# Two experts gathered at once, in a loop of four rounds of 28 steps

## The edit

The loop goes over four pairs of experts, 28 steps each. `sel` holds both experts' columns (256) in the rounded format. The rows of x are normed, multiplied by the gains, and split into high and low once, in the routing; the gather takes both parts (32 matmuls of 256 columns for a pair) into four banks, and their four groups are split from there. The scatter and the transposes of `sel` stand in the loop once for each expert. The routing builds `sel` for the first pair before the gates and the overflow table, and two weight tiles that were split in the routing are split behind it. The table of overflows goes by pairs. Cut to its core:

```diff
-    E, N = N_EXPERTS, MOE_STEPS
-    order = step_order(N)
+    E, N, PAIRS = N_EXPERTS, MOE_STEPS, N_PAIRS
+    STEPS = 2 * N
+    order = step_order(STEPS)
 ...
+        sel = sb("sel", [P, TT, 2 * P], F32R)
         selT = sb("selT", [P, S], F32R)
         slot_gate = sb("slot_gate", [P, 1])
-        xt = sb("x_gained", [P, KC, P])
-        xg = (sb("x_high", [P, KC, P], F32R), sb("x_low", [P, KC, P], F32R))
+        rows = (sb("rows_high", [P, TT, D], F32R), sb("rows_low", [P, TT, D], F32R))
+        xg = (sb("x_high", [P, KC, 2 * P], F32R), sb("x_low", [P, KC, 2 * P], F32R))
 ...
-        def make_sel(dve, G, e, slot_numbers):
-            for t in range(TT):
-                ins = nc.vector.tensor_scalar(sel[:, t, :], slot_numbers, posm[:, t, bass.ds(e, 1)], None, ALU.is_equal)
+        slot_numbers = K.const("slots")
+
+
+        def make_sel(dve, G, pair, slot_numbers):
+            for q in range(2):
+                for t in range(TT):
+                    ins = nc.vector.tensor_scalar(sel[:, t, q * P:(q + 1) * P], slot_numbers, posm[:, t, bass.ds(pair * 2 + q, 1)], None, ALU.is_equal)
             ins.then_inc(G.sel, 1)
 
-        def gather(pe, G, n):
+        GATHERED = (2, 3, 7, 6)
+
+        def gather(pe, G, n, turned):
             pe.wait_ge(G.sel, n + 1)
             pe.wait_ge(K.s_xn, TT)
-            for k in range(KC):
-                for t in range(TT):
-                    last = nc.tensor.matmul(B[2 + k // 4][:, (k % 4) * P:(k % 4 + 1) * P], K.xn[:, t, k * P:(k + 1) * P], sel[:, t, :],
-                                            start=(t == 0), stop=(t == TT - 1))
-                if k % 4 == 3:
-                    last.then_inc(G.gath, 1)
-
-        def gathered_act(act, G, n, groups=(0, 1)):
-            for g in groups:
-                act.wait_ge(G.xt, 2 * n + g + 1)
-                nc.scalar.activation(xg[0][:, 4 * g:4 * g + 4, :], xt[:, 4 * g:4 * g + 4, :], ACT.Copy).then_inc(G.xh, 1)
-
-        def gained_dve(dve, G, n):
-            for g in range(2):
-                dve.wait_ge(G.gath, 2 * n + g + 1)
-                gain = K.gains[:, G_FFN1 + 4 * g:G_FFN1 + 4 * g + 4].unsqueeze(2).broadcast_to([P, 4, P])
-                nc.vector.tensor_tensor(xt[:, 4 * g:4 * g + 4, :], B[2 + g][:].rearrange("p (k n) -> p k n", k=4), gain, ALU.mult).then_inc(G.xt, 1)
+            for g, b in enumerate(GATHERED):
+                if g == 3 and turned is not None:
+                    pe.wait_ge(G.hT, turned)
+                for k in (2 * g, 2 * g + 1):
+                    parts = [(i, t) for t in range(TT) for i in range(2)]
+                    for i, t in parts:
+                        last = nc.tensor.matmul(B[b][:, (k % 2) * 2 * P:(k % 2 + 1) * 2 * P], rows[i][:, t, k * P:(k + 1) * P], sel[:, t, :],
+                                                start=((i, t) == parts[0]), stop=((i, t) == parts[-1]))
+                last.then_inc(G.gath, 1)
+
+        def pair_of(x, g):
+
+            return x[:, 2 * g:2 * g + 2, :].rearrange("p k n -> p (k n)")
+
+        def gathered_act(act, G, n):
+            for g, b in enumerate(GATHERED):
+                act.wait_ge(G.gath, 4 * n + g + 1)
+                nc.scalar.activation(pair_of(xg[0], g), B[b][:], ACT.Copy).then_inc(G.xh, 1)
 
         def gathered_dve(dve, G, n):
-            for g in range(2):
-                dve.wait_ge(G.xh, 2 * n + g + 1)
-                nc.vector.tensor_tensor(xg[1][:, 4 * g:4 * g + 4, :], xt[:, 4 * g:4 * g + 4, :], xg[0][:, 4 * g:4 * g + 4, :].bitcast(F32),
-                                        ALU.subtract).then_inc(G.xg, 1)
+            for g, b in enumerate(GATHERED):
+                dve.wait_ge(G.xh, 4 * n + g + 1)
+                nc.vector.tensor_tensor(pair_of(xg[1], g), B[b][:], pair_of(xg[0], g).bitcast(F32), ALU.subtract).then_inc(G.xg, 1)
 ...
+        def turn_bank(s):
+
+            return B[4][:, 0:S] if s == STEPS - 1 else B[6][:, (s % 2) * S:(s % 2 + 1) * S]
 ...
+            def turn_sel(q):
+                if G.start:
+                    pe.wait_ge(G.add, n * 8 + 4 * q + 4)
+                elif q:
+                    pe.wait_ge(G.add, n * 8 + 4)
+                mine = sel[:, :, q * P:(q + 1) * P].bitcast(F32)
+                transposes(nc, K, B[7], [mine[:, t, :] for t in range(TT)])
+                for t in range(TT):
+                    last = nc.tensor.matmul(B[7][:, S:S + 1], mine[:, t, :], gate[:, t, bass.ds(pair * 2 + q, 1)], start=(t == 0), stop=(t == TT - 1))
+                last.then_inc(G.gps, 1)
+
+            for s in range(STEPS):
+                gate_up(s, 0)
+                if s:
+                    turn(s - 1)
+                gate_up(s, 1)
+                if s == 0:
                     first_step()
-                if c == N - 1:
+                if s == N + 1:
+                    pe.wait_ge(G.hT, n * STEPS + N + 1)
+                    scatter(pe, G, n * 2 + G.start)
+                if s == STEPS - 1:
                     late()
-                    turn(c)
-                if c:
-                    down(c - 1)
-                if c == 2:
-                    if G.start:
-                        pe.wait_ge(G.add, 4 * n + 4)
-                    transposes(nc, K, B[7], [sel[:, t, :] for t in range(TT)])
-                    for t in range(TT):
-                        last = nc.tensor.matmul(B[7][:, S:S + 1], sel[:, t, :], gate[:, t, bass.ds(e, 1)], start=(t == 0), stop=(t == TT - 1))
-                    last.then_inc(G.gps, 1)
-            down(N - 1)
+                    turn(s)
+                if s:
+                    down(s - 1)
+                if s % N == 2:
+                    turn_sel(s // N)
+            down(STEPS - 1)
 ...
+            for s in range(STEPS):
+                if s == N + 1:
+                    finished(0)
+                if s:
+                    turned(s - 1)
+                split(number["guA", s])
+                act.wait_ge(G.stream.used, used("guB", s))
+                if s >= 2:
+                    act.wait_ge(G.hid, n * STEPS + s - 1)
+                nc.scalar.activation(sg[:, s % 2, :], B[4 + s % 2][:, 0:FC], ACT.Silu).then_inc(G.silu, 1)
+                split(number["guB", s])
+                if s == STEPS - 1:
+                    late()
+                    turned(s)
+                if s:
+                    split(number["dn", s - 1])
+            finished(1)
+            split(number["dn", STEPS - 1])
 ...
+            for s in range(STEPS):
+                if s == N + 1:
+                    finished(0)
+                if s:
+                    turned(s - 1)
+                split(number["guA", s])
+                if s == 0:
                     first_step()
-                dve.wait_ge(G.silu, n * N + c + 1)
-                if c >= 2:
-                    dve.wait_ge(G.tp, n * N + c - 1)
-                nc.vector.tensor_tensor(hid[:, c % 2, :], sg[:, c % 2, :], B[4 + c % 2][:, FC:2 * FC], ALU.mult).then_inc(G.hid, 1)
-                if c == N - 1:
-                    gained()
-                    turned(c)
-                split(number["guB", c])
-                if c == N - 1:
-                    gathered()
-                if c:
-                    split(number["dn", c - 1])
-                if c == 2:
-                    dve.wait_ge(G.gps, n + 1)
+                if s == N + 1:
+                    scattered(dve, G, n * 2 + G.start)
+                dve.wait_ge(G.silu, n * STEPS + s + 1)
+                if s >= 2:
+                    dve.wait_ge(G.tp, n * STEPS + s - 1)
+                nc.vector.tensor_tensor(hid[:, s % 2, :], sg[:, s % 2, :], B[4 + s % 2][:, FC:2 * FC], ALU.mult).then_inc(G.hid, 1)
+                split(number["guB", s])
+                if s == STEPS - 1:
+                    late()
+                    turned(s)
+                if s:
+                    split(number["dn", s - 1])
+                if s % N == 2:
+                    dve.wait_ge(G.gps, n * 2 + s // N + 1)
                     nc.vector.tensor_copy(selT[:], B[7][:, 0:S])
                     nc.vector.tensor_copy(slot_gate[:], B[7][:, S:S + 1]).then_inc(G.gst, 1)
+                if s == N + 2:
                     third_step()
 ...
-                gather(pe, G, 0)
-                overflows["PE"] = overflowing(pe, table)
-                with pe.Fori(0, E) as e:
-                    pe_run(pe, G, e, e, lambda: scatter(pe, G, e), lambda: gather(pe, G, e + 1))
+                gather(pe, G, 0, None)
+                overflows["PE"] = overflowing(K, pe, table)
+                with pe.Fori(0, PAIRS) as pair:
+                    pe_run(pe, G, pair, pair, lambda: scatter(pe, G, pair * 2), lambda: gather(pe, G, pair + 1, pair * STEPS + STEPS - 1))
 ...
+                W.prepare(act, "act", first + 1)
                 gathered_act(act, G, 0)
-                overflows["ACT"] = overflowing(act, table)
+                overflows["ACT"] = overflowing(K, act, table)
```

(202 more changed lines are left out.)

80 lines of the change are left out of this document (25 added, 55 removed).

## The program it belongs to

```
x: (1, 256, 1024) float32
first_block:  gated linear attention + SwiGLU, then stick-breaking attention + moe_swiglu, then rms_norm
second_block: two hybrid layers (two attentions each), then rms_norm

def moe_swiglu(h, w_router, w_gate, w_up, w_down):      # h = rms_norm(x, ffn_norm[1]), 256 x 1024
    logits = (h @ w_router).astype(jnp.float32)         # 8 experts
    top_val, top_idx = lax.top_k(logits, 2)
    top_w = jax.nn.softmax(top_val, axis=-1)
    gates = jnp.sum(one_hot(top_idx, 8) * top_w[..., None], axis=-2)
    out = jnp.zeros_like(h)
    for e in range(8):                                  # w_gate[e], w_up[e]: 1024 x 3584, w_down[e]: 3584 x 1024
        y = (jax.nn.silu(h @ w_gate[e]) * (h @ w_up[e])) @ w_down[e]
        out = out + gates[..., e:e + 1] * y
    return out
```

## Baseline

| | before |
|---|---|
| median of 3 runs | 2237.14 us (2236.25 to 2237.37) |
| profiled execution: time, span | 2235.25 us, 2233.4 us |
| granted TensorE clock, mean | 0.983 |
| TensorE matmul busy | 2144.1 us (96%) |
| VectorE busy | 1656.2 us (74%) |
| ScalarE busy | 1420.6 us (64%) |
| chain that ended last: TensorE, VectorE, ScalarE | 89%, 5%, 3% |

### Profiler output for the unedited kernel

The page is one execution under the profiler, slowest core; times in us unless marked ns, Lnnn a source line. Parts: engine busy times, 40 slices in busy tenths (PEclk is TensorE's granted clock), DMA queues, the critical chain, the costliest instruction groups (busy, mean ns, idle before and its releaser), DMA issues.

```text
span 2233.4 us, 28951 instructions
## 1 busy us (share of the span) xinstructions
PE 2144.1 (96%) x10130; PEld 1757.3 (79%) x10131; DVE 1656.2 (74%) x2388; ACT 1420.6 (64%) x2017; POOL 25.5 (1%) x28
## 2 busy tenths in 40 slices
PE   7889999879999999999999999999999999999998
PEld 6668887668888888888888888877788777787876
DVE  5555556558999999999999999995655776565765
ACT  5444446547777777777777777775446655445663
POOL 0000000000000000000000000000110000020000
PEclk9989999889999999999999999999999999999999
DMA  8225554147989899999989898973433444534342
GB/s 320 97 105 183 185 187 169 57 170 281 372 330 375 333 371 345 359 357 348 373 330 376 335 368 331 375 274 139 169 132 133 150 151 170 185 141 146 137 147 94
DMA packets 77157, 536.07 MB, mean 240 GB/s; under 512 B 10624, under 2 KB 10880, under 8 KB 12304
## 3 DMA queue, kind: packets, MB, share of 16 engines
q1 hardware_dynamic: 77072, 534.96, 63.7%
HBM read 533.88 MB, written 1.05 MB: 240 GB/s over the span
## 4 chain that ended last, share of the span: by engine, by line
PE 89%; DVE 5%; ACT 3%; issue 2%; DMA 0%; ACTq 0%; SPq 0%; DVEq 0%
PE bank L219 26%; PE bank L221 26%; PE bank L220 26%; PE bank L727 4%; PE bank L1442 2%; ACT w_high L189 1%; PE bank L2055 1%; DVE w_low L195 1%; PE bank L2054 1%; DVE h L1477 1%; DVE w_low L198 1%; DMA ring<-in_gla_in_tiles 0%; ACT w_high L190 0%; PE bank L2099 0%; PE bank L2100 0%
## 5 line engine op out<-in xcount | busy, mean ns | idle before, releaser
L219 PE MATMUL bank<-w_high,xT_high 128*128 128x512 f32 x1072 | 429.8, 401 | 17.3 <-DVE w_low L195 6.6
L195 DVE TENSOR_TENSOR w_low<-ring,w_high 128x1024 fp32r<-128x1024 f32 x232 | 285.4, 1230 | 209.5 <-ACT w_high L189 206.4
L221 PE MATMUL bank<-w_high,xT_low 128*128 128x512 f32 x1072 | 421.2, 393 | 0.0
L220 PE MATMUL bank<-w_low,xT_high 128*128 128x512 f32 x1072 | 421.0, 393 | 0.0
L189 ACT ACTIVATE w_high<-ring 128x1024 fp32r<-128x1024 f32 x232 | 245.3, 1057 | 248.8 <-PE bank L221 234.2
L219 PE MATMUL bank<-w_high,moe_x_high 128*128 128x512 f32 x896 | 358.8, 400 | 2.2 <-DVE moe_x_low L1461 2.2
L221 PE MATMUL bank<-w_high,moe_x_low 128*128 128x512 f32 x896 | 350.3, 391 | 0.0
L220 PE MATMUL bank<-w_low,moe_x_high 128*128 128x512 f32 x896 | 349.5, 390 | 0.0
L198 DVE TENSOR_TENSOR w_low<-ring,w_high 128x1024 fp32r<-128x1024 f32 x232 | 284.7, 1227 | 0.0
L219 PEld LDWEIGHTS bank<-w_high,xT_high 128*128 128x128 f32 x1072 | 204.1, 190 | 62.2 <-issue 9.3
L190 ACT ACTIVATE w_high<-ring 128x1024 fp32r<-128x1024 f32 x232 | 242.9, 1047 | 0.0
(11 more groups left out here) (346 smaller groups left out, 3165.2 us busy)
## 6 DMA issues: line engine op xcount, KB each, us to landing
moe_ring<-in_moe_tiles SPq DMA_DIRECT2D x144, 1024.0 KB, 4.8
ring<-in_hy_tiles SPq DMA_DIRECT2D x103, 1024.0 KB, 4.8
ring<-in_moe_tiles SPq DMA_DIRECT2D x96, 1024.0 KB, 4.9
ring_wide<-in_moe_tiles SPq DMA_DIRECT2D x96, 1024.0 KB, 4.9
ring<-in_ffn_tiles SPq DMA_DIRECT2D x17, 1024.0 KB, 4.8
ring_wide<-in_ffn_tiles SPq DMA_DIRECT2D x16, 1024.0 KB, 4.8
ring<-in_gla_in_tiles SPq DMA_DIRECT2D x6, 1024.0 KB, 8.3
ring_wide<-in_gla_in_tiles SPq DMA_DIRECT2D x6, 1024.0 KB, 12.2
```

The lines of the kernel that those rows point to most:

```text
L195: self.nc.vector.tensor_tensor(self.low[:, place, FIRST], memory[:, FIRST], self.high[:, place, FIRST].bitcast(F32), ALU.subtract).then_in ...
L219: nc.tensor.matmul(out, x[0], w[0], start=start, stop=False, **more)
L220: nc.tensor.matmul(out, x[0], w[1], start=False, stop=False, **more)
L221: return nc.tensor.matmul(out, x[1], w[0], start=False, stop=stop, **more)
```

## On the chip

The kernel needs nearly the same time, 0.41% less.

| | before | after |
|---|---|---|
| median, same series | 2236.88 us (2236.25 to 2237.37, 5 runs) | 2227.56 us (2225.78 to 2230.33, 5 runs) |
| profiled span | 2233.4 us | 2225.5 us |
| ratio after / before | | 0.9959, 95% interval 0.9948 to 0.9971 |

The change saves 9.3 us, where 17 were forecast; the time lies inside the stated range. The runs after spread over 4.6 us, those before over 1.1 us here (over 5.3 us in the 17 runs of the series further down).

The account below looks back on a forecast made before the run. The prediction took TensorE to bound the expert loop. From 2237.1 us it took 14 for the gather and 4 for the routing, giving 2219, and allowed 1 for pair-boundary waits: 2220 us, range 2213 to 2230.

Parts of the forecast that it names:

- the 18 of the sum: Gains summed over expert loop and routing: 14 us from the gather, 4 us from the routing stage.
- TensorE bounds the expert loop, so what leaves its queue leaves the time: Expert loop: TensorE busy 124.08 of 124.27 us a round; holds if VectorE and ScalarE keep up.
- The gather shrinks from 7.14 to 3.65 us a pair, 3.5 us freed, 14 in all: Expert loop's gather: 32 rounded-format matmuls of 256 columns a pair, 0.114 us each, save 14 us over four pairs.
- The routing gains 4 us: the gather 5.5 us sooner, part of it given back: Routing: weight split and gate sums move behind the selection; later splits and first-round waits on VectorE leave 4 us.
- 1 us allowed for waits at the boundaries of the pairs: Boundaries between pairs in the expert loop: waits add 1 us, bringing the forecast from 2219 to 2220 us.
- the way named for the other side: Pair's end: gather copies and subtractions delay weight splits, TensorE waits some 6 us a round, near 2243 us; slower 0.07.

Follow-up runs that it names:

- the series further down: The second series, in which the follow-up variants were timed; the kernel before the change took 2237.08 us there (17 runs).

## Review

### Why the prediction was right in direction and nearly twice too large

The main cause: the change gained about 21 us and lost about 12 of them at the returns of its longer loop, where the engines stood for code that had to be fetched. With the four rounds written out instead of looped, and nothing else changed in the source, the kernel took 2215.8 us; with the loop 2227.6, before the change 2236.9 to 2237.1. The forecast was a gain of 17 us, to 2220; measured were 9.3. That the time still lay inside the range of 2213 to 2230 is in part luck: the loss was not foreseen, and the other gains came out some 3 us above the 18 of the sum.

- **TensorE bounds the expert loop, so what leaves its queue leaves the time.** This held inside a round, but not at the returns. Without the loop a pair takes 244.51 us with TensorE busy 244.51, at full clock; before, two experts took 248.5.
- **The gather shrinks from 7.14 to 3.65 us a pair, 3.5 us freed, 14 in all.** The mechanism was right and the size nearly: the 256-column matmul moved on every 0.12 us, not 0.114, so 3.83 us a pair, 3.3 us freed, 13.2 in all. Without the loop the stretch from the first to the last scatter shrank by 15.7 us (990.58 to 974.93); of the further 2.4 us, 1.4 are seven waits of 0.2 us behind the short loop's returns (whether by the jump itself or by two loads of ScalarE's activation table that stand at each return was not taken apart), and 1 us is not put down to anything.
- **The routing gains 4 us: the gather 5.5 us sooner, part of it given back.** Low: counted from the transposes ahead of the routing, the gather came 5.7 us sooner and the first scatter 5.4. With the weight split put back between logits and ranking that stretch took 30.1 us, without it 27.6, before 33.1: moving it is worth 2.5 us, and the rest of the routing 2.9. Part of the split's 4.6 us was given back, as forecast; the sum put too little on the rest.
- **1 us allowed for waits at the boundaries of the pairs.** This step failed: the three returns between the pairs cost 11.8 us, by the difference to the kernel without loops. Nor was it the way named for the other side, that the next gather's four copies and four subtractions, in front of the weight splits, make TensorE wait 6 us a round: without the loop they stand at the same place and TensorE has no wait there. It was the loop's jump back. In the loop the two queues that fetch code moved 42 and 51 packets instead of 5 and 6; so the body of 14 steps ran from code already on the chip, and the body of 28 was fetched anew every round. TensorE stood 3.4, 1.7 and 1.9 us at the three returns, VectorE up to 3.4 us where TensorE alone was written out, and after two of the three stops TensorE's granted clock, at 2.4 GHz until then, fell partly to 1.2 GHz (mean 0.76 over the next 7.2 us), which cost about 1.7 us each time. The kernel before with nothing but its trip doubled to two experts took 2244.7 us, 7.6 us more, so the cost comes with the length of the body and not with the new gather. The table loads on ScalarE, 1.28 us each, go with the loop too, but the kernel before has them at seven returns and lost 0.2 us at each.

What the sum missed is thus not in any one engine's work. With only TensorE's rounds written out the time stayed at 2227.3 us, as VectorE came back 3.4 us late and TensorE then waited 2.8 us for its product; with only those of ScalarE and VectorE it was 2224.4, as TensorE itself stood 2.0 us a return. Either late engine holds the others, so the two losses overlap instead of adding.

The Trainium skill, page "Runtime: NRT & Kernel Launch", section "Instruction fetch mechanics", says that a taken branch whose target isn't in the window of code on the chip forces a fetch before execution goes on, and gives TensorE room for 2048 instructions. The trace agrees: a round of one expert before has 579 matmuls and 579 weight loads on TensorE and returned without a fetch, a round of a pair has 1125 and 1124 and did not. VectorE's return was late too, with far fewer instructions (249 recorded in a round of a pair, 127 in a round of one expert), so no run here shows the limit for that engine. The same section of the Trainium skill also says that straight code is streamed with the cost mostly hidden; that too agrees, as the kernel without loops fetched 35 and 23 packets in the same stretch and TensorE had no wait from it.

In numbers: 13.2 for the gather, 2.4 for the rest of the loop's work, 5.4 for the routing, less 11.8 for the returns, is 9.2 us; measured were 9.3. So close a match is chance: the terms come from single profiled runs, and the start of the routing alone lies up to 2.9 us apart between them.

### What to carry to other kernels

Merging two trips of a hardware loop into one is not free though it halves the returns: look at the code queues of the profile before and after, and if the packets in the loop jump (here 11 to 93), look for stops at the returns. Then either keep the body short enough that it isn't fetched again (here that held for 14 steps and not for 28; no run lies between), or write the loop out on every engine that takes part; writing it out on some alone won little (here 0 and 3 us of 12). Where a step's waits all lie ready and the profile says "issue", or names a releaser that feeds a later tile, suspect the code.

### What the runs showed of the hardware that was not expected

- A return to code that had to be fetched stopped TensorE for 1.7 to 3.4 us in the changed kernel, and VectorE for 2.8 to 3.4 us where it stopped; a return to a short body (14 steps) cost 0.2 us. The length of the body does not fix the cost for each engine: in the kernel before with two experts in a trip, TensorE's code was fetched anew and it stood at most 0.8 us.
- How long TensorE stood hung on when the code came: it went on 2.5 to 2.9 us after the start of a 16 KB packet on its code queue, at six returns of two kernels. Where that packet started ahead of the round's last matmul, part of this was covered.
- A stop of TensorE of 1.9 us (at 1249.87) was followed by a granted clock of 0.76 over 7.2 us, one of 1.7 us (at 1002.72) by none. With only ScalarE and VectorE written out, one of 2.4 us was followed by none and one of 1.9 us by 0.76 again. So the length of the stop alone does not decide: the clock after it is a second cost, about 1.7 us here, that comes at some returns only.
- The spread of the runs does not show the cause: the looped kernel's runs lay within 4.6 us and the four without loops within 0.4 us, but the kernel before, with hardly any fetches, spread over 5.3 us in 17 runs.
